# A hybrid decoder layer on eight cores: another order for the projections and the convolution ahead of the attention

## The chip, the cores and the metric

One Trainium2 chip, all 8 cores. Each core takes one of the 8 prompt sequences (2048 tokens, 16 meta tokens in front) and 4 of the 32 samples; the cores don't talk to each other. The metric is the device time in microseconds of the slowest core, the median over runs; lower is better. The engines are TensorE (PE), VectorE (DVE), ScalarE (ACT), GpSimd (POOL) and SyncE (SP, which here only issues DMAs).

## The reference

```python
h = rms_norm(x, norm_mix)                                  # x: 16 meta tokens + 2048, D = 1024
q, k, v, bg, cg, xc, ga, gb = split(h @ w_in)              # 512 x 6, then 1024 x 2
z = q . k / 8 + bias_h                                     # 8 heads of 64, strictly causal
o = sum_s exp(log_sigmoid(z_s) + sum_{s<j<t} log_sigmoid(-z_j)) v_s
u = cg * xc                                                # 512 channels
y_conv = bg * (w0 u[t-2] + w1 u[t-1] + w2 u[t])
x = x + (sigmoid(ga) * (o @ w_att_out) + sigmoid(gb) * (y_conv @ w_conv_out)) @ w_o
x = x + swiglu(rms_norm(x, norm_ffn))                      # d_ff 2816
y = rms_norm(x, norm_final)
```

A sample does the same for one token, whose attention reads 8192 cached keys and values through a page table, and whose convolution reads two stored rows. Outputs are y, k and v of every prompt token and sample, and the last two rows of u.

## The kernel before

**One list gives the order.** Python builds a list `order` of items (`emit`, line 259), and each engine's program walks it once and takes up only what is its own. `whole(key)` (line 270) stands for a group of matmuls into one PSUM bank and its drain, `turn_next` (line 281) for the transposes of one normalised x tile and the request of the x tile two further on. So the list fixes the order on every engine and every DMA queue; semaphores do the rest. Groups take the eight PSUM banks in turn, and a group waits until the one before it on its bank is drained.

**First part** (lines 276 to 323). x arrives in tiles of 128 tokens (three buffers `xt`, SP, line 1496). ACT sums the squares (968), DVE scales (1339), PE transposes (782), DVE writes hT with the norm's weight (1166); tile 16 is the meta tokens and samples (20 rows). After tile 16 and tiles 0 and 1 come k and v of the meta tokens (785), q of them and their transposed keys (790, 794), and qb, the samples' q spread over partitions by a float32 product (802). Then the convolution runs in rounds `ci` of 512 tokens, first ci = 4 for the 20 extra columns. In each round, for each n of four channel blocks, groups cg, xc and bg of 8 matmuls (799) are made, and one x tile is turned. ACT copies cg (1032). DVE multiplies it into xc to give u in `ubuf` (1214). POOL makes w0 u (1415) in one of two `cvt` buffers, DVE adds w1 u (1235) and w2 u (1238) and multiplies with bg (1241). The first group of a round waits until the round's four tiles are turned. The results of rounds 2 and 3 go out to HBM (yspill), as does hT of these rounds (hspill), and the last rows of u (convout). POOL asks for the six 2 MB weights in a row: w_qkv, then w_conv (1384, 1386).

**proj(0)** then makes k, v, q of the first 512 tokens in banks 5 to 7: DVE copies (1184) into one of two staging buffers that SP stores to HBM; POOL casts to bf16 (1399, 1408), PE transposes k (794). v's cast of tile 0 waits for both yspills, whose buffer it overwrites.

**Attention** (lines 435 to 470): 164 steps in four chunks of 512 queries (17, 33, 49, 65 steps). A step is: scores on PE (882), exp (984) and ln (996) on ACT, running sums on DVE (1109, 1111, 1119), two more products on PE (905, 917), exp (1010) on ACT, values on PE (941). Into each step `give` mixes groups of the coming projections (k, v, q) or of the merge (gates and output projections, 822 and 825), and one item of `dec`, the samples' work. This is a chain of two pairs of samples: 64 items K (POOL gathers 512 KB of keys, 1371, multiplies by qb, 1434, and DVE reduces, 1124), a softmax in six items, and 32 items V (two gathers and four matmuls, 810), then odT. The first pair's K, the second pair's K, the first pair's V: all but the last in this order inside the first part and the attention. 16 of the first pair's K stand in rounds 2 and 3 of the convolution, with the first gathers (K0) ahead of the rounds. Before, the 16 + 153 slots up to odT of the first pair are all taken and the last 11 steps carry no such item.

**Behind it** come merge(3) with the first FFN tiles (turn2), each S3 and each output group O taking one item of the second pair's softmax and V, then the gate/up stage of the FFN, which takes the rest of them, and the down projection. The queue of POOL also carries the weights w_m, w_o, w_gu, w_ao and w_d.

Of the kernel before, what the change touches and what calls it, by code (L numbers as in the profile page):

```python
# [13 lines left out]
D = 1024  # L14
T = 2048
NM = 16
# [49 lines left out]
def build_program(cache_rows=NPHYS * 64):  # L66
# [36 lines left out]
    with contextlib.ExitStack() as es:  # L103
# [78 lines left out]
        cgt = [S0.take([128, 512]) for _ in range(2)]  # L182
# [108 lines left out]
        turn_next(3)  # L291
        whole("k", 16)
        emit("kcast", 16)
        whole("v", 16)
        emit("vcast", 16)
        turn_next(1)
        whole("q", 4, 0)
        whole("kt", 16)
        whole("qb", 0)
        emit("K0", 0)  # L300
        turn_next(1)
        held = []
        for ci in (4, 0, 1, 2, 3):
            for n in range(4):
                whole("cg", ci, n)
                whole("xc", ci, n)
                if held:
                    emit("drain", held.pop())
                open_group(("bg", ci, n))
                emit("mm", ("bg", ci, n), 0, 8)  # L310
                held.append(("bg", ci, n))
                if ci < 4:
                    turn_next(1)
                if ci in (2, 3):
                    emit(*dec.pop(0))
                    emit(*dec.pop(0))
                if ci == 3 and n == 0:
                    emit("yspill", 0)
                    emit("hspill", 0)
        emit("drain", held.pop())  # L320
        emit("yspill", 1)
        emit("hspill", 1)
        emit("convout")
# [73 lines left out]
        give(10 ** 6, False)  # L397
        NG = NCH // 2
# [73 lines left out]
        while dec:  # L472
            sample_item(dec.pop(0))
# [21 lines left out]
        dec = [("soft", 1, n) for n in range(6)] + samples_v(1)  # L495
# [117 lines left out]
        x_land = [sem("x_land%d" % i) for i in range(3)]  # L613
# [91 lines left out]
        def pe_program(pe):  # L705
            def inputs(key):
# [14 lines left out]
                elif kd in ("cg", "xc", "bg"):  # L721
                    if key[1] == 4 and key[2] == 0:
                        pe.wait_ge(wc_land[{"bg": 0, "cg": 1, "xc": 2}[kd]], 16)
# [241 lines left out]
        def act_program(act):  # L965
# [47 lines left out]
            cgs = 0  # L1013
            fgs = 0
            act.wait_ge(cf_land, 16)
            for it in order:
                kd = it[0]
                if kd == "x":
                    m = number["norm", it] - 1
                    act.wait_ge(x_land[m % 3], 16 * (m // 3 + 1))  # L1020
# [4 lines left out]
                    norm(xt[m % 3][0:rows_of(it[1]), :], rows_of(it[1]), m, xn[m % 2])  # L1025
                elif kd == "drain" and it[1][0] == "cg":
# [3 lines left out]
                    if cgs >= 2:  # L1030
                        act.wait_ge(drain_sem["u_made"], cgs - 1)
                    act.copy(cgt[cgs % 2][:, 0:n], bank(*key)[:, 0:n]).then_inc(drain_sem["cg_in"], 1)
                    cgs += 1
# [54 lines left out]
        def dve_program(dve):  # L1088
# [32 lines left out]
            def k_reduce(j):  # L1121
                ch = j % NCH
                dve.wait_ge(k_multiplied, j + 1)
# [30 lines left out]
            it_xc = [0]  # L1154

            def drain(key):
# [5 lines left out]
                dve.wait_ge(*done(*key))  # L1162
# [32 lines left out]
                elif kd == "q":  # L1195
                    c, n = key[1:]
                    if c == 4:
# [5 lines left out]
                elif kd == "xc":  # L1203
                    ci, n = key[1:]
                    k = it_xc[0]
                    it_xc[0] += 1
                    dve.wait_ge(*drained("cg", ci, n))
                    cg = cgt[k % 2]
# [6 lines left out]
                elif kd == "bg":  # L1215
                    ci, n = key[1:]
                    m = number["yc_made", key]
                    cv = cvt[(m - 1) % 2]
                    w0, w1, w2 = (cw[:, n * 3 + j:n * 3 + j + 1] for j in range(3))
                    dve.wait_ge(*drained("xc", ci, n))  # L1220
                    if ci == 4:
# [7 lines left out]
                        dve.wait_ge(cv_three, m)  # L1229
                        dve.tensor_tensor(ycE[:, n, :], out[:, NM:NM + ND], cv[:, 0:ND], ALU.mult).then_inc(up, 1)  # L1230
                    else:
# [8 lines left out]
                        dve.wait_ge(cv_three, m)  # L1240
# [128 lines left out]
        def pool_program(pool):  # L1369
# [342 lines left out]
```

## Time and profile before

| what | us |
|---|---|
| median of 3 runs (1820.24 to 1872.52) | 1821.95 |
| the profiled execution | 1801.75 |
| its span, slowest core (cores 1777.0 to 1800.0) | 1800.0 |
| PE busy | 1433.9 (80%) |
| DVE busy | 948.2 (53%) |
| ACT busy | 694.9 (39%) |
| POOL busy | 693.3 (39%) |
| first matmul of the attention's scores | 235.6 |
| granted TensorE clock, mean of the core | 0.913 |

Busy time is what an engine spent inside instructions, so 80% for PE is an average over stages that are limited by different things; the chain that ended last goes by PE for 49%, by DMA for 17%, by DVE for 14%. All times in this text are microseconds from the start of the span of the slowest core. The first part ends at 204.4, proj(0) at 235.6, the attention at about 1072.

### The profile page before, as it was taken

To read this page: it belongs to the slowest core of one execution; us is meant where nothing else is said; L and a number is where in the kernel's file an instruction comes from. 1 tells how busy PE (TensorE), PEld (TensorE's weight loads), DVE (VectorE), ACT (ScalarE), POOL (GpSimd) and SP (SyncE) were. 2 spreads that over 40 slices of the span, in tenths; PEclk is the share of its full clock that TensorE was granted. 3 is DMA by queue.
4 is the path that set the end of the run, shared out by engine and by line. 5 is a ranking of instruction groups with operands and counts; after the bars stand their busy time and mean duration, and the time that the engine had idled before them with its cause. 6 is when DMAs were issued, how large, how long until landed. Compare 5 with 4: busy or idle time off the path is not lost.

```text
span 1800.0 us, 23060 instructions; the slowest of 8 cores (1777.0 to 1800.0 us)
## 1 busy us (share of the span) xinstructions
PE 1433.9 (80%) x6844; PEld 568.9 (32%) x6844; DVE 948.2 (53%) x1521; ACT 694.9 (39%) x839; POOL 693.3 (39%) x536
## 2 busy tenths in 40 slices
PE   2687487887578878887998894774699988899998
PEld 1343132322122222222332232321244443344443
DVE  3578578998558879686455553531122233212122
ACT  1221045665456757575566663300011211211111
POOL 1138558887047767675344401241232000000000
PEclk9798799999878979898999997897899998999999
DMA  9414534443365755566989727579997423233221
GB/s 179 128 59 152 141 113 146 158 146 130 73 144 130 163 140 194 163 162 127 203 145 144 122 88 169 119 153 186 154 165 125 87 97 121 83 71 71 48 94 60
DMA packets 67437, 231.88 MB, mean 129 GB/s; under 512 B 8486, under 2 KB 8742, under 8 KB 62710
## 3 DMA queue, kind: packets, MB, share of 16 engines
q0 software_dynamic: 46224, 164.35, 44.7%
q1 hardware_dynamic: 21094, 66.07, 11.0%
q8 instruction: 60, 0.98, 0.2%
q14 instruction: 59, 0.48, 0.1%
HBM read 299.14 MB, written 28.45 MB: 182 GB/s over the span
## 4 chain that ended last, share of the span: by engine, by line
PE 49%; DMA 17%; DVE 14%; issue 10%; ACT 6%; POOL 2%; SPq 1%; DVEq 0%; ACTq 0%; another core or an unknown queue 0%; POOLq 0%
PE ps L844 16%; PE ps L822 6%; PE ps L849 5%; PE ps L799 4%; DMA arena<-cache_v,arena 4%; DVE arena L1109 3%; DMA arena<-x 3%; DMA arena<-x1s 3%; PE ps L917 3%; DMA arena<-w_m 3%; PE ps L941 2%; PE ps L810 2%; DMA x1s<-arena 2%; DVE arena L1111 2%; PE ps L905 2%
## 5 line engine op out<-in xcount | busy, mean ns | idle before, releaser
L1434 POOL TENSOR_TENSOR arena<-arena 128x1024 f32<-128x1024 f32 x128 | 302.6, 2364 | 133.8 <-DVE arena L1119 73.5
L844 PE MATMUL ps<-arena 128*128 128x512 bf16 (+1 forms) x1760 | 319.1, 338 | 0.0
L1010 ACT ACTIVATE arena<-ps,arena 128x1024 bf16<-128x1024 f32 (+1 forms) x160 | 164.7, 1030 | 188.6 <-PE ps L918 184.7
L822 PE MATMUL ps<-arena 128*128 128x512 bf16 x768 | 206.2, 417 | 39.0 <-DMA arena<-w_m 36.5
L984 ACT ACTIVATE arena<-ps,arena 128x1024 f32<-128x1024 f32 (+1 forms) x160 | 164.7, 1029 | 109.0 <-PE ps L886 67.6
L1371 POOL DMA_INDIRECT arena<-cache_v,arena x128 | 132.3, 1034 | 184.8 <-PE ps L810 157.8
L844 PEld LDWEIGHTS ps<-arena 128*128 128x128 bf16 x1760 | 146.0, 98 | 172.2 <-issue 11.7
L1307 DVE TENSOR_TENSOR arena<-ps,arena 128x512 bf16<-128x512 f32 (+1 forms) x110 | 62.5, 584 | 248.3 <-PE ps L844 248.2
L1076 ACT ACTIVATE arena<-ps 128x512 f32<-128x512 f32 (+1 forms) x110 | 56.5, 513 | 315.3 <-PE ps L844 315.2
L849 PE MATMUL ps<-arena 128*128 128x512 bf16 (+1 forms) x748 | 168.7, 388 | 0.0
L1124 DVE TENSOR_REDUCE arena<-arena 128x16 f32<-128x1024 f32 x128 | 155.2, 1213 | 16.2 <-POOL arena L1434 16.1
L1472 POOL DMA_DIRECT2D arena<-w_gu x22 | 12.0, 545 | 377.0 <-PE ps L844 329.4
L996 ACT ACTIVATE arena<-arena 128x1024 bf16<-128x1024 f32 (+1 forms) x160 | 154.5, 965 | 0.2
L968 ACT ACTIVATE arena<-arena 128x1024 bf16<-128x1024 f32 (+2 forms) x51 | 53.8, 1055 | 260.1 <-DVE arena L1316 88.5
L1371 POOL DMA_INDIRECT arena<-cache_k,arena x128 | 131.2, 1025 | 23.8 <-issue 11.9
L1109 DVE TENSOR_TENSOR arena<-arena 128x512 bf16<-128x512 bf16 x128 | 116.0, 907 | 19.0 <-ACT arena L996 18.7
L822 PEld LDWEIGHTS ps<-arena 128*128 128x128 bf16 x768 | 80.2, 106 | 144.7 <-issue 75.2
L917 PE MATMUL ps<-arena 128*128 128x512 bf16 (+1 forms) x320 | 95.9, 383 | 33.6 <-ACT arena L996 33.6
L810 PE MATMUL ps<-arena 128*16 128x512 bf16 x256 | 68.5, 388 | 54.3 <-DMA arena<-cache_v,arena 49.8
L799 PE MATMUL ps<-arena 128*128 128x512 bf16 (+1 forms) x480 | 96.9, 360 | 18.3 <-DVE arena L1166 11.0
L882 PE MATMUL ps<-arena 64*128 64x512 bf16 (+1 forms) x320 | 91.7, 367 | 22.3 <-ACT arena L1010 15.4
L905 PE MATMUL ps<-arena 128*128 128x512 bf16 (+1 forms) x256 | 72.6, 366 | 42.9 <-DVE arena L1119 42.8
(144 smaller groups left out, 1697.6 us busy)
## 6 DMA issues: line engine op xcount, KB each, us to landing
arena<-w_m POOLq DMA_DIRECT2D x32, 768.0 KB, 9.0
arena<-w_gu POOLq DMA_DIRECT2D x22, 1024.0 KB, 8.1
arena<-x SPq DMA_DIRECT2D x32, 512.0 KB, 5.6
arena<-x1s SPq DMA_DIRECT2D x32, 512.0 KB, 3.8
x1s<-arena SPq DMA_DIRECT2D x16, 512.0 KB, 4.1
y<-arena SPq DMA_DIRECT2D x16, 512.0 KB, 2.7
arena<-w_d POOLq DMA_DIRECT2D x2, 2816.0 KB, 35.8
kp<-arena SPq DMA_DIRECT2D x16, 256.0 KB, 2.5
```

The costliest lines, as they stand in the source:

```text
L799: return pe.matmul(out[:, 0:512 if ci < 4 else NM + ND], w[:, n, nn * 128:(nn + 1) * 128], h_cols(ci, n), start=st, stop=sp_)
L822: return pe.matmul(out, w[:, off + n, :], rhs[:, n, :], start=st, stop=sp_)
L844: return pe.matmul(out[:, 0:nn], w[:, 0 if kd == "fg" else 1, n, (f % 2) * 128:(f % 2) * 128 + 128], h2[:, n, c0:c0 + nn], start=st, stop=sp_)
L849: return pe.matmul(out[0:rows, :], aT[:, n, tl * 128:tl * 128 + rows], wd_t[:, n, hf * 512:(hf + 1) * 512], start=st, stop=sp_)
L917: pe.matmul(Z[:, a, t0:512], ntri_b, sp[:, a, t0:512], start=False, stop=True, skip_group_check=True)
L984: act.activation(e_t[s % 2][:, :, cols(s):512], pz(s)[:, :, cols(s):512], AF.Exp, bias=sbb[:, h:h + 1]).then_inc(e_made, 1)
L996: act.activation(sp_t[s % 2][:, :, cols(s):512], e_t[s % 2][:, :, cols(s):512], AF.Ln, bias=1.0).then_inc(sp_made, 1)
L1010: act.activation(w_t[s % 2][:, :, cols(s):512], pz(s)[:, :, cols(s):512], AF.Exp, bias=sbb[:, h:h + 1]).then_inc(wt_made, 1)
L1109: dve.tensor_tensor(pair_t, sp[:, 0, :], sp[:, 1, :], ALU.add).then_inc(pair_made, 1)
L1124: dve.tensor_reduce(z_t[:, :, ch * TK:(ch + 1) * TK].rearrange("p h t -> p t h"), kch[j % 3].rearrange("p (t h d) -> p t h d", t=TK, h=8), ...
L1371: pool.indirect_dma_start(out=buf, out_offset=None, in_=src, in_offset=bass.IndirectOffsetOnAxis(ap=idxa[:, pr, ch:ch + 1], axis=0),).then ...
L1434: pool.tensor_tensor(k3, k3, qb_t.unsqueeze(1).broadcast_to([128, TK, 512]), ALU.mult).then_inc(k_multiplied, 1)
```

## The change

It does this:
- POOL asks for the convolution's weights ahead of q, k, v.
- x tiles have seven buffers in place of three (three old ones, one in the space of QT, and the three buffers `kch` of the samples' keys), so SP asks for the first seven at once.
- Five tiles are turned first. Each round then makes its four cg groups, its four xc groups and its four bg groups, with a tile turned behind every third group. The 20 extra columns go along with round 0. The meta tokens' k, v, q, kt and qb come after round 1, hspill in round 2, yspill at the end of rounds 2 and 3, convout behind the last xc.
- cg and cvt have four buffers each, one for each n, and buffers of their own for the extra columns. ScalarE, not POOL, makes w0 u. DVE's wait for the bg group stands ahead of the last product only.
- No K stands in the first part: the first gathers come after proj(0), and all 64 + 64 K items go into attention steps. What is left of `dec` at the end goes on into merge(3).

```diff
-        cvt = [R0.take([128, 512]) for _ in range(2)]
+        cvt = [R0.take([128, 512]) for _ in range(2)] + [z_t[:, 4 * i:4 * i + 4, :].rearrange("p a b -> p (a b)") for i in range(2)]
+        cgE = R0.take([128, 4, NM + ND])
+        cvE = R0.take([128, 4, ND])
...
-        xt = [S0.take([128, D]) for _ in range(3)]
+        Q0 = Region(arena, QT.start, QT.end)
+        NX = 7
+        xt = [S0.take([128, D]) for _ in range(3)] + [Q0.take([128, D])] + kch
...
-        turn_next(3)
-        whole("k", 16)
...
-        emit("K0", 0)
-        turn_next(1)
-        held = []
-        for ci in (4, 0, 1, 2, 3):
-            for n in range(4):
-                whole("cg", ci, n)
-                whole("xc", ci, n)
...
-                if ci < 4:
-                    turn_next(1)
-                if ci in (2, 3):
-                    emit(*dec.pop(0))
-                    emit(*dec.pop(0))
...
+        turn_next(5)
+        for ci in range(4):
+            for j, kd in enumerate(("cg", "xc", "bg")):
+                if ci == 0:
+                    for n in range(4):
+                        whole(kd, 4, n)
+                for n in range(4):
+                    whole(kd, ci, n)
+                    if (4 * j + n) % 3 == 2:
+                        turn_next(1)
+                if ci == 3 and kd == "xc":
+                    emit("convout")
+            if ci == 1:
+                whole("k", 16)
+                emit("kcast", 16)
+                whole("v", 16)
+                emit("vcast", 16)
+                whole("q", 4, 0)
+                whole("kt", 16)
+                whole("qb", 0)
+            if ci == 2:
+                emit("hspill", 0)
+                emit("hspill", 1)
+            if ci >= 2:
+                emit("yspill", ci - 2)
...
         fill += proj(0)
         give(10 ** 6, False)
+        emit("K0", 0)
...
-        while dec:
-            sample_item(dec.pop(0))
...
-        dec = [("soft", 1, n) for n in range(6)] + samples_v(1)
+        dec += [("soft", 1, n) for n in range(6)] + samples_v(1)
...
+                elif kd == "drain" and it[1][0] == "xc" and it[1][1] < 4:      # in ScalarE's program
+                    ci, n = it[1][1:]
+                    u0 = 2 + NM + ci * 512
+                    act.wait_ge(*drained("xc", ci, n))
+                    if ci >= 1:
+                        act.wait_ge(*drained("bg", ci - 1, n))
+                    act.mul(cvt[n], ubuf[:, n, u0 - 2:u0 + 510], cw[:, n * 3:n * 3 + 1]).then_inc(cv_one, 1)
...
             for g in (1, 2, 0):
+                pool.dma_start(out=wc_t[g], in_=wconv_in[g]).then_inc(wc_land[g], 16)
+            for g in (1, 2, 0):
                 pool.dma_start(out=wq_t[g], in_=wqkv_in[g]).then_inc(wq_land[g], 16)
-            for g in (1, 2, 0):
-                pool.dma_start(out=wc_t[g], in_=wconv_in[g]).then_inc(wc_land[g], 16)
...
-                    if m >= 3:
-                        sp.wait_ge(scaled, m - 2)
+                    if m >= NX:
+                        sp.wait_ge(scaled, m - NX + 1)
```

## Rows read from the trace of the kernel before

**Rows 1.** Windows, rounds 0, 2, 3: busy us (instructions), clock, DMA share, GB/s.
```profile
core 7: us, PE busy (x) PEld busy (x) DVE busy (x) ACT busy (x) POOL busy (x), PEclk, DMA share, GB/s
68.20:95.30 27.10, 24.59 (x144) 11.98 (x144) 19.96 (x40) 7.77 (x16) 7.15 (x4) 0.93 0.21 74
...
122.20:160.20 38.00, 26.41 (x129) 11.92 (x130) 31.23 (x31) 5.06 (x10) 28.13 (x17) 0.82 0.24 75
160.20:204.40 44.20, 31.04 (x120) 12.63 (x120) 31.54 (x30) 2.35 (x4) 40.46 (x24) 0.80 0.46 151
```

**Rows 2.** Timeline, x tile 3: start us, us, engine line [idle before <-releaser].
```profile
41.36 1.06 ACT L968 ACTIVATE arena<-arena 128x1024 bf16<-128x1024 f32 x1 [6.56 <-DMA arena<-x]
...
45.05 1.20 DVE L1166 TENSOR_TENSOR arena<-ps,arena 128x1024 bf16<-128x1024 bf16 x1
```

**Rows 3.** DMA issues of the first part: count, KB each, median us to landing.
```profile
arena<-w_qkv POOLq DMA_DIRECT2D x3, 1024.0 KB, 23.2
arena<-w_conv POOLq DMA_DIRECT2D x3, 1024.0 KB, 43.0
```

**Rows 4.** Timeline of DVE, one n of round 1.
```profile
106.46 0.69 DVE L1214 TENSOR_TENSOR arena<-ps,arena 128x512 f32<-128x512 f32 x1 [0.33 <-PE ps L799]
107.06 0.74 DVE L1235 SCALAR_TENSOR_TENSOR arena<-arena 128x512 f32<-128x512 f32 x1
107.91 0.99 DVE L1238 SCALAR_TENSOR_TENSOR arena<-arena 128x512 f32<-128x512 f32 x1
...
109.61 1.22 DVE L1166 TENSOR_TENSOR arena<-ps,arena 128x1024 bf16<-128x1024 bf16 x1
...
112.08 0.69 DVE L1214 TENSOR_TENSOR arena<-ps,arena 128x512 f32<-128x512 f32 x1 [0.32 <-PE ps L799]
```

**Rows 5.** The chain that ended last, pieces of round 0: start us, us, what.
```profile
81.13 0.45 PE ps L782 x8
81.58 5.18 PE ps L799 x24
```

**Rows 6.** Timeline of PE, the start of round 1.
```profile
95.35 4.87 PE L799 MATMUL ps<-arena 128*128 128x512 bf16 x14 [2.52 <-DVE arena L1166]
```

**Rows 7.** Groups of instructions, 0 to 235: busy us, mean ns, idle before.
```profile
L1235 DVE SCALAR_TENSOR_TENSOR arena<-arena 128x512 f32<-128x512 f32 x16 | 23.9, 1491 | 0.0
...
L1032 ACT COPY arena<-ps 128x512 f32<-128x512 f32 (+1 forms) x20 | 10.0, 504 | 56.2 <-PE ps L799 54.9 <-DVE arena L1211 1.2
...
L802 PE MATMUL ps<-arena 20*128 20x512 f32 x2 | 2.0, 1122 | 15.3 <-DVE arena L1198 15.3
...
L1227 DVE SCALAR_TENSOR_TENSOR arena<-arena 128x4 f32<-128x4 f32 x4 | 1.1, 264 | 0.4
```

**Rows 8.** Timeline from the convolution's end to the first attention step.
```profile
209.92 0.61 POOL L1408 CAST arena<-arena 128x512 bf16<-128x512 f32 x1 [4.18 <-DMA ysp<-arena]
...
221.36 1.42 DVE L1184 COPY arena<-ps 128x512 f32<-128x512 f32 x2 [11.56 <-DMA kp<-arena]
...
235.64 0.38 PE L882 MATMUL ps<-arena 64*128 64x256 bf16 x2 [0.95 <-DVE arena L1202]
```

**Rows 9.** Windows of the last chunk, line L984 alone: ACT busy (one a step).
```profile
721.00:830.00 109.00, 21.81 (x21) 0.94 0.63 164
830.00:1036.00 206.00, 36.15 (x34) 0.95 0.85 145
1036.00:1072.00 36.00, 9.62 (x9) 1.00 0.35 110
```

**Rows 10.** Groups, DVE L1109, in 721 to 830, then 830 to 1036.
```profile
L1109 DVE TENSOR_TENSOR arena<-arena 128x512 bf16<-128x512 bf16 x17 | 12.9, 756 | 5.4 <-ACT arena L996 5.3
...
L1109 DVE TENSOR_TENSOR arena<-arena 128x512 bf16<-128x512 bf16 x30 | 12.5, 417 | 2.3 <-ACT arena L996 2.3
```

**Rows 11.** Waits, 445 to 510: total us, times, longest.
```profile
PE ps L822 <- DMA arena<-w_m: 23.6, 1, 23.6
```

**Rows 12.** Windows of merge(3), before and in its output groups; columns as Rows 1.
```profile
1079.60:1177.90 98.30, 60.39 (x423) 30.04 (x424) 48.43 (x83) 33.83 (x41) 22.91 (x23) 0.79 0.67 142
1177.90:1212.00 34.10, 25.03 (x97) 7.98 (x98) 7.96 (x12) 0.00 (x0) 13.14 (x14) 0.95 0.77 147
```

More of the change, by code:

```diff
@@ L177, in build_program @@
         ubuf = R0.take([128, 4, 2 + NM + T])
-        cvt = [R0.take([128, 512]) for _ in range(2)]
+        cvt = [R0.take([128, 512]) for _ in range(2)] + [z_t[:, 4 * i:4 * i + 4, :].rearrange("p a b -> p (a b)") for i in range(2)]
+        cgE = R0.take([128, 4, NM + ND])
+        cvE = R0.take([128, 4, ND])
         S0 = Region(arena, OTR.start, GTR.end)
-        xt = [S0.take([128, D]) for _ in range(3)]
+        Q0 = Region(arena, QT.start, QT.end)
+        NX = 7
+        xt = [S0.take([128, D]) for _ in range(3)] + [Q0.take([128, D])] + kch
         xn = [S0.take([128, D], BF16) for _ in range(2)]
-        cgt = [S0.take([128, 512]) for _ in range(2)]
+        cgt = [S0.take([128, 512]) for _ in range(2)] + [Q0.take([128, 512]) for _ in range(2)]
         kT = KV.take([128, 4, T], BF16)
@@ L612, in build_program @@
         cf_land, cb_land, pt_land, ready = sem("cf_land"), sem("cb_land"), sem("pt_land"), sem("ready")
-        x_land = [sem("x_land%d" % i) for i in range(3)]
+        x_land = [sem("x_land%d" % i) for i in range(NX)]
         wq_land = [sem("wq_land%d" % i) for i in range(3)]
@@ L721, in inputs @@
                 elif kd in ("cg", "xc", "bg"):
+                    if key[1] == 4 and key[2] == 0 and kd == "cg":
+                        pe.wait_ge(*drained("turn", 16))
                     if key[1] == 4 and key[2] == 0:
@@ L1024, in act_program @@
                         act.wait_ge(inverted, m - 3)
-                    norm(xt[m % 3][0:rows_of(it[1]), :], rows_of(it[1]), m, xn[m % 2])
+                    norm(xt[m % NX][0:rows_of(it[1]), :], rows_of(it[1]), m, xn[m % 2])
                 elif kd == "drain" and it[1][0] == "cg":
@@ L1029, in act_program @@
                     act.wait_ge(*done(*key))
[L1030 to L1033, printed above, removed]
+                    if 1 <= key[1] < 4:
+                        act.wait_ge(*drained("xc", key[1] - 1, key[2]))
+                    act.copy(cgt[key[2]] if key[1] < 4 else cgE[:, key[2], :],
+                             bank(*key)[:, 0:n]).then_inc(drain_sem["cg_in"], 1)
+                elif kd == "drain" and it[1][0] == "xc" and it[1][1] < 4:
[5 more added lines that the diff above has]
+                    act.mul(cvt[n], ubuf[:, n, u0 - 2:u0 + 510], cw[:, n * 3:n * 3 + 1]).then_inc(cv_one, 1)
                 elif kd == "exp1":
@@ L1122, in k_reduce @@
                 ch = j % NCH
+                if j == 0:
+                    dve.wait_ge(*all_drained("yc_made"))
                 dve.wait_ge(k_multiplied, j + 1)
@@ L1161, in drain @@
                     return
-                dve.wait_ge(*done(*key))
+                if kd != "bg":
+                    dve.wait_ge(*done(*key))
                 if kd == "turn":
@@ L1196, in drain @@
                     c, n = key[1:]
+                    if c == 0 and n == 0:
+                        dve.wait_ge(*all_drained("yc_made"))
+                        dve.wait_ge(scaled, 17)
                     if c == 4:
@@ L1338, in dve_program @@
                     r = inv_root(rows, m)
-                    dve.tensor_scalar(xn[m % 2][0:rows, :], xt[m % 3][0:rows, :], r, None, ALU.mult).then_inc(scaled, 1)
+                    dve.tensor_scalar(xn[m % 2][0:rows, :], xt[m % NX][0:rows, :], r, None, ALU.mult).then_inc(scaled, 1)
                 elif kd == "ft":
@@ L1420, in pool_program @@
                         pool.wait_ge(idx_made, 1)
+                        pool.wait_ge(scaled, 17)
                     else:
```

42 lines of the change are left out of this document (7 added, 35 removed).

## The prediction

> **What bounds the kernel now.** The chain that ended last is spread over TensorE, DMA and VectorE, so no one engine bounds the kernel, and each stage has to be read for itself. The edit touches the stretch ahead of the attention, so next come the windows by round of the convolution. Rounds 0 and 1 (512 tokens, 12 groups of 8 matmuls, 4 tiles turned) start at 68.2 and 95.3 and last 27 us; rounds 2 and 3 last 38.0 and 44.2 us, with PE busy 26 and 31 of them and POOL 28 and 40 [rows 1]. They are the rounds that carry the samples' K items. The first round waits for x: the norm of tile 3 starts when its DMA lands at 41.36, and its turned form is written from 45.05 on [rows 2]; the next x tile comes later still, since SP stands behind the meta tokens' stores when it should ask for it. Meanwhile the q/k/v weights land before the convolution's (medians 23.2 and 43.0 us from issue) [rows 3].
>
> Then the inside of an undisturbed round: VectorE goes from 106.46 to 112.08 for one set of three groups and a turned tile, with 0.32 us idle [rows 4], and PE needs 5.18 us for the 24 matmuls and 0.45 for the tile [rows 5]. PE is the bound by a hair, except at the round's end, where it waits 2.52 us for VectorE to write the last turned tile [rows 6].
>
> **The start: 22 us earlier.** Conv weights now lead the queue and take the places where the q/k/v weights landed, the second of them 23.2 us after its issue [rows 3], well ahead of need. x tile 3 is the last thing wanted. Seven x tiles are now asked for at once, but before, too, at least one was always in flight up to 41.36, so I take that landing over unchanged: turned form ready at 46.3, first full group at 46.3 instead of 68.2. In one place the rule of the Trainium skill (page "DMA: Bandwidth & Descriptors", section "Queues, rings and completion order") bears on this: each DMA engine takes turns between the queues that have work, a packet at a time. By it a longer x queue beside the same weights queue brings no tile sooner, and the start stays at 46.3. If instead the longer queue gave x a larger share, the start could move as far as the weights, about 23 us earlier still; no trace here shows that.
>
> **The rounds: longer than 27, shorter than 38.** The order is now four cg, four xc, four bg groups, with turned tiles behind the 3rd, 6th, 9th and 12th group. PE alone needs 12 x 1.73 + 4 x 0.45 = 22.5, plus about 1.75 for a first group at the lower clock (24 matmuls 5.2 us, the first group after a wait twice as long). But VectorE's bg work (two scalar_tensor_tensor and the product) now all lies at the end. Its pitches, start to start [rows 4]: 0.60 (xc), 0.85 (L1235), 1.70 (L1238 and the product), 2.15 for a turned tile and the next norm (109.61 to 112.08 less the idle). The product by w0 leaves POOL, where it ran beside L1238; L1235, of the same shape, takes 0.74 against its 0.99, so I take 0.25 off and a bg drain is 2.3. PE finishes the fourth xc at 8 x 1.73 + 2 x 0.45 = 14.7; from there VectorE has 0.6, four times 2.3, one turned tile and norm 2.15 and the last turned tile 1.2: the next round starts at 28.0, and with the cold group 29.7. ScalarE's product takes about what its copy takes, 0.5 to 0.6 us [rows 7], four times a round beside 19 us of idle [rows 1]: no cost, and should ScalarE fall behind, each would add itself to the tail, 2.4 us a round.
> Round 0 also has the meta and sample columns, four bg of them in VectorE's tail (four small instructions of up to 0.26 us each [rows 7], every one waiting for the one before: 1.2 in all, my estimate), and 1 us of small matmuls: 35.3. It ends at 81.6. Round 1: 29.7, and then the meta k, v, q, kt, qb moved here. Their 24 matmuls lie in PE's wait; the rest is three copies of 0.6, a cast, eight tiny copies and two float32 products of 1.1 [rows 7], 5.1 on the path: 116.4. Round 2: 29.7, 146.1. Round 3 has no turned tile: 15.6 to the last xc, 0.6 and four times 2.3: 171.5, PE being through 3 us sooner, against 204.4. The 16 K items that left these rounds had also stretched the first scalar_tensor_tensor to a mean of 1.49 us [rows 7] from 0.74 [rows 4].
>
> Here a second rule is weighed. The row shows L1238 at 0.99 us [rows 4] beside POOL's product. The Trainium skill (page "GPSIMD Engine Reference", section "8. Key points") says that GpSimd shares its SBUF interfaces with VectorE and contends with instructions that have two SBUF inputs; L1238 has two and the gone product was GpSimd's, so by the rule the gain ahead of the attention is 42 us; if the 0.99 is its own, it is 38. The same rule speaks against the change further on, where the multiplies go, and there a row gives the price (below).
>
> **The stretch to the first attention step: 9 us shorter.** Before, from 204.4 to 235.6, v's first cast waited 4.18 us for the spill of y, and the third k copy 11.56 us for a store of k, queued behind the spills of h and y and the tiny rows of the conv outputs [rows 8]. Now both h spills and y 0 leave a round earlier, convout half a round; only y 1 (about 4.5 us) still precedes. PE's 8 + 4 groups of 1.73 and transposes are 21.8 us and begin 3 before VectorE's end; the store still costs some 3. I get 193 for the first z, 42.5 before 235.6 [rows 8]. What is late next is v's cast behind y 1. SP's order: x requests, convout, y and h spills stand in it ahead of k's stores; none is later than before. The two first gathers now wait for all kcasts of chunk 0 on POOL; landing 5 us into the first step, no step needs them for its own product, about 1 us.
>
> **The 16 K items in the attention: 12 us back.** One sample item goes with each of 164 steps. In the last chunk (65 steps) the paces are, from the windows with the count of exp1 [rows 9]: 109/21 = 5.19 us with K, 206/34 = 6.06 with V, 36/9 = 4.00 with nothing. After: chunks 0 and 1 have a K in each step as before up to the last two; chunk 2 trades 8 soft steps at its head for 8 soft steps later. Chunk 3 has 36 K, 1 lead and 28 V, none free: 36 x 5.19 + 29 x 6.06 = 362.6, before 351: +11.6. That K's multiply slows the attention's own sum is seen in L1109: 756 ns beside it, 417 without [rows 10]. By the Trainium skill's rule on GpSimd this is to be expected of an instruction with two SBUF inputs; the trace agrees. At the head of chunk 2 PE waits 23.6 us for w_m, behind w_o [rows 11]. K gathers now stand in POOL's queue behind w_o and three w_m, but two are ahead of them, and their steps are frozen by the same landings; bound below 0, above 10, taken +1.
>
> **The rest of the samples: +7.** 4 V and odT of the first pair slide into merge(3), the softmax of the second pair into its output groups, and 28 instead of 23 V into the gate/up stage, where a V costs its 4 matmuls, 0.9: +4.5. The output stretch took 34.1 us with 8 V, PE busy 25.0 [rows 12]; with 4 V but the exposed chain (DVE three passes, exp, two copies, gathers: about 17 before the first V) I get 36. The part before it is 98.3 with PE busy 60, room for 4 V. Bounds: -5 and +16. w_d's long transfer catches the same third f as before.
>
> **Sum.** -42.5 + 11.6 + 1 + 7 = -23 against 1801.75 of the profiled execution (span 1800.0). The median shown is 1822, 20 above it; the difference is carried over: **1799**.
>
> **Rivals.**
> - B, the moved items are hidden: if the steps wait on ScalarE and PE only, K and V in free steps cost nothing, 1822 - 42 = 1780. For it: three ScalarE passes of 21.81/21 = 1.04 make 3.1 us a step already. Against: 5.19 with K, 4.00 without [rows 9]. 0.13.
> - E, the rounds run at PE's pace, 24.3 in place of 29.7 in rounds 1 and 2 and some of it in 0 and 3: 18 more, 1781. For: VectorE idles early in each round. Against: its queue is in order. 0.10.
> - D, x doesn't come as asked: if seven tiles in the queue gain nothing and the weights' new order delays tile 3 so that the first group starts near 68 as before, 22 are missing: 1821. For: x tiles and weights already landed side by side [rows 2, 3]. 0.13.
> - C, slower: the samples' chain, pushed into the last chunk, merge(3) and its output groups, is paced by gathers. There each V with its output group took 34.1/8 = 4.3 us [rows 12]. At 4.3 for each of 16 items it is 69 - 42.5 = +26: 1848. It decides from 42.5/16 = 2.7 us per moved item. Against: most land in steps at 1.2 more. 0.10.
> - A, the sum as it stands, 1784 to 1816: 0.54.
>
> **Numbers.** 1799; the range 1772 to 1830 takes in B, E, D and A's ends and leaves out C and the tails. Two per cent, about what a measurement of this kernel can tell from no change, lies at 1785.5 and 1858: faster 0.27 (B, E and A's lower end), slower 0.06 (C's upper half), same 0.67.
>
> **What the profile after would show.** First full convolution group at 46 to 47 (at 68: D). Rounds near 35, 35, 30, 25; PE waiting some 5 us for L1166's successor at their ends (2 or less: E). L1238's successor at 0.75. First z near 193; no 11 us wait for a store. In the last chunk steps with K at 5.2, V to the end (at 4.0: B). A V wait over 2.7 us each in merge(3) and its outputs: C. Wrong altogether if POOL's K multiply waits for a gather behind w_o longer than PE does for w_m.

## The result, and the profile after

The changed kernel takes **0.983 of the time before** (95% interval 0.980 to 0.985, 1.7% less). The medians, 1821.1 before and 1818.2 us after, hide this, as half of the few runs after were disturbed ones: the other two took 1787 and 1788 us. The forecast was 1799, so the kernel came out about 11 us faster than forecast.

The profiled execution of after took 1787.99 us, 13.8 less than the one of before, which itself was some 20 us quicker than the other runs of before. So the two traces show less of a difference than the runs do, and the first view says why a part of it is missing. Here are the spans and the mean granted clock of every core of after:

```profile
core 0: 1756.9 us, clock 0.927
core 1: 1765.2 us, clock 0.924
...
core 6: 1786.4 us, clock 0.903
core 7: 1778.2 us, clock 0.908
```

Cores 0 and 1 stand apart, at a higher clock and some 10 to 20 us shorter than most others. A window of core 0, and the same of core 7, tell where (columns as in Rows 1):

```profile
210.00:290.00 80.00, 67.70 (x332) 26.11 (x331) 73.32 (x101) 47.97 (x57) 69.37 (x47) 0.98 0.47 151
...
210.00:290.00 80.00, 72.68 (x314) 26.84 (x313) 64.65 (x96) 47.56 (x57) 63.43 (x43) 0.80 0.43 137
```

Here core 7 was granted 0.80 where core 0 had 0.98; cores 2 to 6 had 0.75 to 0.79 there, and all six 0.79 to 0.82 from 160 to 210. In a second profile of the same kernel, taken on another chip beside the experiments (called "the changed kernel again" below), no core was under 0.90 from 160 to 290. Stages are therefore compared with both. The "first exp" is the start of the attention's first exp, 2.0 to 2.1 us behind the first z (its first matmul of scores) that the prediction dates. The table gives medians over the eight cores, and differences between such medians, in us:

| | before | after | changed kernel again |
|---|---|---|---|
| first exp of the attention | 237.1 | 211.4 | 202.8 |
| first exp to last chunk (99 steps) | 479.0 | 480.7 | 478.9 |
| last chunk, to its last exp (64 steps) | 348.5 | 347.7 | 344.2 |
| merge(3), its outputs and the rest | 725.1 | 734.5 | 735.2 |
| end | 1789.7 | 1774.3 | 1761.1 |

So all of the gain lies ahead of the attention; the attention itself costs nothing or gains 4, and what is behind it loses 10. Next, the chain of waits of core 7 through the first two rounds (start, us, what):

```profile
4.77 43.64 DMA arena<-x
48.60 1.16 ACT arena L965 x2
...
51.08 1.23 DVE arena L1170
...
52.45 7.55 PE ps L796 x24
...
73.30 1.74 PE ps L796 x8
...
86.44 0.76 DVE arena L1245
...
87.98 1.22 DVE arena L1170
...
89.33 7.88 PE ps L796 x24
```

Up to 48.6 it is x that is waited for; then come the norm of an x tile and the drain of a turned tile (L1170, which answers to L1166), and the first full group starts at 52.45, 16 us before the 68.20 of [rows 1]. In the round, the chain follows TensorE's 24 + 56 + 56 + 8 matmuls until 75, and from there VectorE, which goes through the small columns, four bg drains and two turned tiles until 89.2. TensorE has finished the round at 78.9 and waits. Its wait for turned tiles from 50 to 156 us (total, times, longest):

```profile
PE ps L796 <- DVE arena L1170: 16.4, 2, 10.4
```

The longer of the two is the one at the end of round 0, the other, 6.0, that of the start; one more, of 7.3, ends at 156, behind round 2. And the windows of core 7, round by round (columns as in Rows 1; the meta tokens' matmuls lie at the end of the second and the head of the third, up to 124.8):

```profile
52.30:89.20 36.90, 26.48 (x192) 13.28 (x192) 22.97 (x53) 11.90 (x27) 0.00 (x0) 0.93 0.37 122
89.20:120.90 31.70, 30.48 (x152) 13.93 (x152) 19.12 (x29) 10.26 (x20) 0.00 (x0) 0.92 0.00 1
120.90:156.30 35.40, 25.63 (x134) 12.02 (x134) 21.89 (x39) 7.54 (x14) 1.19 (x2) 0.90 0.21 63
156.30:184.20 27.90, 27.74 (x105) 11.48 (x106) 11.19 (x17) 5.23 (x8) 0.00 (x0) 0.80 0.16 58
```

The 2.52 us at the end of a round [rows 6] have become 10.4. The first two rounds are longer than the 27.1 of [rows 1]; the last two, 38.0 and 44.2 before, are shorter, and POOL's 28 and 40 us in them are gone.

### The profile page after: what moved, and what is told of

The parts are those of the page before. It is cut to its first block, busy times and chain, and to the rows that moved or that the text cites. A ratio compares the mean times of both kernels' runs of the same rounds, so it can differ in the third digit from the quotient of the medians.

```text
span 1786.4 us, 23067 instructions; the slowest of 8 cores (1756.9 to 1786.4 us)
## 1 busy us (share of the span) xinstructions
PE 1456.5 (82%) x6844; PEld 575.2 (32%) x6844; DVE 930.9 (52%) x1521; ACT 705.5 (39%) x855; POOL 663.5 (37%) x520
## 3 DMA queue, kind: packets, MB, share of 16 engines
q1 hardware_dynamic: 21094, 66.07, 10.6%
## 4 chain that ended last, share of the span: by engine, by line
PE 53%; DMA 16%; DVE 13%; issue 9%; ACT 6%; POOL 2%; DVEq 0%; SPq 0%; ACTq 0%; POOLq 0%
PE ps L841 17%; PE ps L819 6%; PE ps L846 5%; PE ps L796 4%; DMA arena<-cache_v,arena 4%; DMA arena<-w_m 3%; DMA arena<-x 3%; PE ps L914 3%; DVE arena L1112 3%; PE ps L782 3%; PE ps L938 2%; PE ps L807 2%; DMA arena<-x1s 2%; PE ps L879 2%; PE ps L902 2%
## 5 line engine op out<-in xcount | busy, mean ns | idle before, releaser
L841 PE MATMUL ps<-arena 128*128 128x512 bf16 (+1 forms) x1760 | 321.8, 340 | 0.0
L819 PE MATMUL ps<-arena 128*128 128x512 bf16 x768 | 213.4, 428 | 57.7 <-DMA arena<-w_m 51.7
L981 ACT ACTIVATE arena<-ps,arena 128x1024 f32<-128x1024 f32 (+1 forms) x160 | 164.4, 1028 | 122.0 <-PE ps L883 78.9
L846 PE MATMUL ps<-arena 128*128 128x512 bf16 (+1 forms) x748 | 168.8, 388 | 0.0
L914 PE MATMUL ps<-arena 128*128 128x512 bf16 (+1 forms) x320 | 99.9, 398 | 37.5 <-ACT arena L993 37.5
L1112 DVE TENSOR_TENSOR arena<-arena 128x512 bf16<-128x512 bf16 x128 | 120.3, 940 | 16.3 <-ACT arena L993 16.2
L796 PE MATMUL ps<-arena 128*128 128x512 bf16 (+1 forms) x480 | 97.8, 363 | 23.2 <-DVE arena L1170 23.2
L807 PE MATMUL ps<-arena 128*16 128x512 bf16 x256 | 68.9, 392 | 53.5 <-DMA arena<-cache_v,arena 48.6
L846 PEld LDWEIGHTS ps<-arena 128*128 128x128 bf16 (+1 forms) x748 | 73.7, 99 | 91.2 <-issue 8.2
```

Source lines behind the costliest of these rows:

```text
L796: return pe.matmul(out[:, 0:512 if ci < 4 else NM + ND], w[:, n, nn * 128:(nn + 1) * 128], h_cols(ci, n), start=st, stop=sp_)
L819: return pe.matmul(out, w[:, off + n, :], rhs[:, n, :], start=st, stop=sp_)
L841: return pe.matmul(out[:, 0:nn], w[:, 0 if kd == "fg" else 1, n, (f % 2) * 128:(f % 2) * 128 + 128], h2[:, n, c0:c0 + nn], start=st, stop=sp_)
L846: return pe.matmul(out[0:rows, :], aT[:, n, tl * 128:tl * 128 + rows], wd_t[:, n, hf * 512:(hf + 1) * 512], start=st, stop=sp_)
L914: pe.matmul(Z[:, a, t0:512], ntri_b, sp[:, a, t0:512], start=False, stop=True, skip_group_check=True)
L981: act.activation(e_t[s % 2][:, :, cols(s):512], pz(s)[:, :, cols(s):512], AF.Exp, bias=sbb[:, h:h + 1]).then_inc(e_made, 1)
```

## The experiments

The ratios are to the kernel before, of runs on the same chip, with the 95% interval; the changed kernel itself has 0.983 on its first chip and 0.985 on another. "First exp" is the median over the cores.

### Only the samples' keys moved

From the kernel before, nothing is changed but that the first pair's 16 K items leave the convolution; as in the change, the first gathers come after proj(0), and what is left of `dec` goes on into merge(3) (not shown):

```diff
-        emit("K0", 0)
...
-                if ci in (2, 3):
-                    emit(*dec.pop(0))
-                    emit(*dec.pop(0))
...
         give(10 ** 6, False)
+        emit("K0", 0)
```

> The kernel before with one part of the change alone: the 16 K items leave rounds 2 and 3 and go into attention steps, the first gathers come after proj(0), what is left goes into merge(3). Theory (K items stretched the rounds, and in the last chunk they find room): rounds 2 and 3 fall from 38 and 44 us to about 27 and 24, the first attention step comes 25 to 31 us earlier, the last chunk stays near 350 us, the rest costs 5: total 20 to 26 us less, ratio 0.986 to 0.989. Rival 1 (the price in the attention as forecast): the last chunk takes 360 or more and the total gains 10 or less, ratio 0.994 or above. Rival 2 (the clock takes it back): the granted clock falls to 0.81 behind the denser rounds, as in the changed kernel, on most cores.

Measured 0.984 (0.981 to 0.987). It was run once more, beside the changed kernel itself on one chip:

> The kernel before with the K items moved alone, for the comparison with the changed kernel on one chip. Theory: the two are within 3 us of each other, ratio 0.983 to 0.985. Rival: the changed kernel is 5 us or more faster.

> The changed kernel itself, beside the kernel before and beside the next kernels on one chip. Theory (what the K items cost the rounds is the whole gain): ratio 0.983 to 0.985, the same as with the K items moved alone. Rival (the other parts add to it): 3 us or more below the kernel with the K items moved alone. On the clock: if the 0.81 of the first profile belongs to that chip and hour and not to the kernel, it is absent here and the first attention step comes near 203.

Measured 0.982 (0.978 to 0.986) for the keys alone and **0.985 (0.982 to 0.987) for the whole change**; first exp at 202.3 and 202.8. The windows of the keys' move alone in this second run, core 7, rounds 1 to 3:

```profile
95.11:121.98 26.87, 24.35 (x128) 11.60 (x129) 19.95 (x28) 7.75 (x16) 7.44 (x4) 0.94 0.24 79
121.98:148.86 26.88, 24.36 (x129) 11.62 (x129) 19.06 (x25) 5.05 (x10) 7.45 (x4) 0.94 0.00 1
148.86:173.00 24.14, 24.14 (x104) 10.48 (x104) 12.02 (x16) 2.34 (x4) 7.44 (x4) 0.93 0.16 67
```

Without POOL's multiplies every round takes 27, the last one less; nothing else in it had been slow. This edit alone gives the gain of the whole change, within the intervals and at the same first exp. All that the rest of the change does, the 16 us of an earlier start included, comes to nothing.

### Two parts undone that had no effect

x is asked for three tiles ahead, as the tiles' buffers are freed, and not seven:

```diff
-                    if m >= NX:
-                        sp.wait_ge(scaled, m - NX + 1)
+                    if m >= 3:
+                        sp.wait_ge(scaled, m - 2)
```

> The changed kernel, but x tiles are asked for as before, three ahead of the scaling (the seven buffers stay). Theory (seven requests at once share the DMA engines, so the tile that is wanted first lands later): tile 3 is normed near 41 us as in the kernel before, not at 48.6, the first full convolution group starts near 46, not at 52, and the first attention step comes up to 6 us earlier, total 0 to 6 us less than the changed kernel (ratio to before 0.979 to 0.983). Rival (the landing is set by the weights' bytes alone): tile 3 still near 48, no difference. Second rival: later tiles come late in round 0 and the 6 us are lost again there.

Measured 0.986 (0.984 to 0.988). ScalarE's norms on core 7, which start as tiles 2, 3 and 4 land:

```profile
33.32 1.06 ACT L965 ACTIVATE arena<-arena 128x1024 bf16<-128x1024 f32 x1 [5.53 <-DMA arena<-x]
42.03 1.06 ACT L965 ACTIVATE arena<-arena 128x1024 bf16<-128x1024 f32 x1 [7.26 <-DMA arena<-x]
49.61 1.06 ACT L965 ACTIVATE arena<-arena 128x1024 bf16<-128x1024 f32 x1 [6.14 <-DMA arena<-x]
```

After, with seven in the queue, tiles 3 and 4 have theirs at 41.86 and 48.60; before, tile 3 at 41.36 [rows 2]. A longer queue brings no tile sooner.

Then the product by w0 goes back to POOL, in the new order of groups:

```diff
-                    act.mul(cvt[n], ubuf[:, n, u0 - 2:u0 + 510], cw[:, n * 3:n * 3 + 1]).then_inc(cv_one, 1)
+                    pool.tensor_scalar(cvt[n], ubuf[:, n, u0 - 2:u0 + 510], cw[:, n * 3:n * 3 + 1], None,
+                                       ALU.mult).then_inc(cv_one, 1)
```

> The changed kernel, but POOL and not ScalarE makes the product by w0. Theory (VectorE's bg drains are the tail of each round, and POOL beside them slows the second scalar_tensor_tensor from 0.76 to 0.99): bg drain 2.5 instead of 2.3, each round 1 us longer, first attention step 3 to 5 us later, ratio to before 0.984 to 0.986. Rival (the product's engine is of no account, the tail has slack or the clock decides): same rounds, same ratio 0.9826.

Measured 0.983 (0.981 to 0.985), first exp at 202. A row of VectorE at the tail of round 0:

```profile
86.98 0.75 DVE L1238 SCALAR_TENSOR_TENSOR arena<-arena 128x512 f32<-128x512 f32 x1
```

With POOL doing the product the second scalar_tensor_tensor still takes 0.75, not the 0.99 of [rows 4]: in the new order the product is done while the xc groups drain, and no longer lies beside it. What slowed it was the overlap, and the order of groups had already ended that. The other way of ending it does the same: in the old order of groups with the product on ScalarE (the run of the old order below) the mean is 0.75, and in the old order with POOL's product (the keys moved alone) single ones take 0.99.

### The start and the rounds' tail

The x norm is run one turned tile ahead of the turning instead of two:

```diff
-        for m in range(2):
-            emit("x", tiles[m])
-        nx = [2]
+        emit("x", tiles[0])
+        nx = [1]
```

> The changed kernel, with each x tile's norm put one turned tile ahead in the order and not two. Theory (tile 3's turned form is written only after VectorE has scaled tile 4, which stands before it in VectorE's queue and lands 7 to 8 us later): the first full convolution group starts at 46 to 47 and not at 52 to 53, the first attention step comes up to 6 us earlier, total 3 to 6 us less than the changed kernel, unless later x tiles then hold a round up. Rival (the start waits for tile 3 itself or for the weights): start stays at 52.

Measured 0.981 (0.978 to 0.984), first exp 198.6. VectorE and TensorE of core 7:

```profile
45.30 1.22 DVE L1169 TENSOR_TENSOR arena<-ps,arena 128x1024 bf16<-128x1024 bf16 x1 [1.26 <-PE ps L778]
...
46.67 5.71 PE L795 MATMUL ps<-arena 128*128 128x512 bf16 x13 [0.63 <-DVE arena L1169]
```

So the last turned tile, which stood at 51.08 in the changed kernel, can be drained at 45.30 with x landing just as before: it had not been waiting for x tile 3 but, in VectorE's in-order queue, behind the scale of x tile 4.

The turns go behind the 2nd, 4th, 6th and 8th group of a round, not the 3rd, 6th, 9th and 12th, so that none stands at the end of VectorE's tail:

```diff
-                    if (4 * j + n) % 3 == 2:
+                    if 4 * j + n in (1, 3, 5, 7):
```

> The changed kernel with one number changed: the four tiles of a round are turned behind groups 2, 4, 6 and 8 instead of 3, 6, 9 and 12. Theory (each round's first group waits for the last turned tile, which stands behind VectorE's four bg drains): PE's wait at the round's end of about 5 us goes, rounds 1 and 2 go from 35.6 and 31.6 to about 30 and 25, the first attention step comes 10 to 15 us earlier, ratio to before 0.974 to 0.978. Rival 1 (VectorE's whole load sets the rounds): 2 us a round at most. Rival 2 (the clock): the rounds shorten but the granted clock of 0.81 starts earlier and more cores have it, so the total stays at 0.98 or above. Rival 3: in round 0 x tiles are not there yet and PE waits for DMA instead.

Measured **0.975** (0.973 to 0.978), first exp 187.0. TensorE's wait for turned tiles, from 50 to 150 us:

```profile
PE ps L796 <- DVE arena L1170: 7.4, 1, 7.4
```

Only the wait of the start is left; those of 10.4 and 7.3 at the ends of rounds 0 and 2 are gone. The change's tail was the cost.

The two together, and with SP asking for x three items earlier than its place in the order (`range(4) if m == 0 else (m + 3,)`):

> The previous kernel, with the tiles turned behind groups 2, 4, 6 and 8 of a round, and with SP asking for each x tile three items ahead, past the meta tokens' stores. Theory: start 6 us earlier, PE's wait at the rounds' ends gone, and no wait for x in round 2 (about 2 to 5 us in the kernel that only turns early): first attention step at 175 to 180, ratio 0.970 to 0.973. Rival 1: what the first part gains is lost to PE's wait for x in round 0, whose tiles land 7 us apart: first attention step at 185 or later. Rival 2: a lower granted clock takes it.

Measured 0.974 (0.971 to 0.977), first exp again 187.0: not less than by turning early alone. TensorE's greatest wait from 45 to 150 us, and the longest of its five pieces:

```profile
PE ps L778 <- DVE arena L1346: 9.4, 5, 5.1
```
```profile
88.14 0.86 PE L778 MATMUL ps<-arena 128*128 128x128 bf16 x8 [5.10 <-DVE arena L1346]
```

It starts 6 us sooner and then waits 9.4 us for tiles to be scaled (L1346) that it now turns as soon as they come.

Last, on top of that, after asking for the convolution's first weights, POOL holds its later ones and all of w_qkv back until x tile 3 has landed:

```diff
                 pool.dma_start(out=wc_t[g], in_=wconv_in[g]).then_inc(wc_land[g], 16)
+                if g == 1:
+                    pool.wait_ge(x_land[4], 16)
```

> The kernel that turns early and asks ahead, and in which POOL asks for the weights behind the first (cg) only once x tile 3 has landed. Theory (x tiles and weights take turns on the DMA engines, 7 to 8 us for a pair; alone an x tile needs 3 to 4): tile 3 lands near 25 and not at 41, the first full convolution group starts near 30, xc and bg weights land 7 and 14 us later, round 0 waits a little for them, and the first attention step comes 10 to 15 us earlier than without the wait, ratio 0.965 to 0.968. Rival (x tiles don't come faster alone, each waits for something else): tile 3 near 38, no gain or a loss, since the weights come later.

Measured **0.968** (0.965 to 0.972), first exp 171.0, 16 us sooner than without the wait: the best of all. ScalarE on core 7:

```profile
17.74 1.06 ACT L964 ACTIVATE arena<-arena 128x1024 bf16<-128x1024 f32 x1 [7.32 <-DMA arena<-x]
...
19.49 1.06 ACT L964 ACTIVATE arena<-arena 128x1024 bf16<-128x1024 f32 x1 [0.30 <-DMA arena<-x]
...
25.04 1.06 ACT L964 ACTIVATE arena<-arena 128x1024 bf16<-128x1024 f32 x1 [2.03 <-PE ps L778]
```

With the first weights landed and the rest held back, the second x tile is there under 2 us after the first, and from the third on ScalarE waits for TensorE, not for x; beside weights the tiles were 7 to 10 us apart. The full groups start at 33.85. The weights held back are late for no one: up to 200 us TensorE waits for no weight. It was x that the start had waited for.

The old order of groups (cg, xc, bg for each n, the bg drain held back by one, a tile turned behind each) was put back into the changed kernel:

> The changed kernel with one part undone: the rounds go channel block by channel block again (cg, xc, bg of one n, then a turned tile), with the bg drain held back one group as before. Start, buffers, weights' order, ScalarE's product, the meta tokens' place and the samples' items stay. Theory (four bg drains in a row behind the last xc, ahead of the last turned tile, are what lengthens the rounds): start at 52 to 53 as in the changed kernel, rounds of 27 plus 4 for the extra columns and 6 to 8 for the meta tokens' groups, first attention step at 187 to 190 and not at 203, ratio 0.974 to 0.977, the same as turning early gives. Rival (the rounds are long for another reason, such as x tiles landing late or ScalarE's part): rounds 0 and 2 stay at 36 and 31, ratio 0.983 to 0.985.

Measured 0.980 (0.978 to 0.983), first exp 193.2, 10 us better than the changed kernel and 3 to 6 short of what was expected. TensorE's and ScalarE's waits, 45 to 180 us:

```profile
ACT arena L970 <- DMA arena<-x: 15.7, 3, 6.0
...
PE ps L801 <- DVE arena L1175: 10.8, 3, 6.1
```

The tails are 2.35 us again, two of the three waits; the third, 6.1, is at the start, where the drains of the extra columns now stand behind the scale of an x tile that has not landed.

### Where the attention's cost went

The last 16 K items of the first pair are left out of the changed kernel (`dec = [("K", 0, ch) for ch in range(NK0)]`, NK0 = 48; the softmax reads what lay in their columns), so it has as many in the attention as the kernel before:

> The changed kernel with the last 16 K items of the first pair left out (their gathers, multiplies and reductions; the softmax reads what lay in those columns), so that the attention and what follows carry as many items as in the kernel before. Its difference to the changed kernel is the whole price of 16 items moved into the attention. Theory (they found room): the last chunk takes 345 us as before, the part from merge(3) to the first wait for w_d is 3 to 5 us shorter, total 3 to 6 us less, ratio 0.981 to 0.983. Rival (the price as forecast, 19.6 us): ratio 0.974 or below.

Measured 0.980 (0.977 to 0.984). In another set of runs, on another chip, the changed kernel has 0.985, and the intervals overlap. The medians over the cores end at 1760.0 here and 1761.1 there. From first exp to the end it is 1555.6 against 1558.3: **by this pair of profiles the 16 items cost 3 us in all**. The two ratios, 0.980 and 0.985, would make it 7; either is far below the 19.6 forecast. The last chunk, core 7, was cut into windows of 21, 16, 18 and 9 steps; the second and the fourth are shown (one exp1 a step; us, ACT busy, clock, DMA share, GB/s), of before, the changed kernel again, and sixteen fewer:

```profile
830.10:933.10 103.00, 16.97 (x16) 0.92 0.85 156
...
1036.40:1072.00 35.60, 9.62 (x9) 1.00 0.34 110
```
```profile
785.10:878.00 92.90, 16.94 (x16) 0.87 0.62 179
...
980.10:1026.10 46.00, 9.60 (x9) 1.00 1.00 177
```
```profile
787.70:891.90 104.20, 16.94 (x16) 0.90 0.82 157
...
994.90:1030.50 35.60, 9.60 (x9) 1.00 0.31 104
```

The first of each pair holds K items in the changed kernel, V items in the others: 92.9 against 103.0 and 104.2. The other holds V items in the changed kernel and nothing in the others: 46.0 against 35.6. So 10 lost and 10 gained. The other two windows differ by no more than 3.1.

The same windows with all instructions (columns as in Rows 1), of before and then of the changed kernel again, show whose time this is:

```profile
830.10:933.10 103.00, 86.91 (x346) 28.07 (x347) 49.94 (x90) 57.33 (x55) 46.95 (x43) 0.92 0.85 156
1036.40:1072.00 35.60, 33.66 (x147) 11.53 (x148) 20.75 (x45) 27.13 (x27) 0.00 (x0) 1.00 0.34 110
```
```profile
785.10:878.00 92.90, 76.32 (x290) 25.22 (x291) 65.51 (x90) 57.03 (x55) 60.70 (x41) 0.87 0.62 179
980.10:1026.10 46.00, 41.90 (x180) 13.79 (x180) 24.12 (x45) 27.21 (x27) 20.96 (x19) 1.00 1.00 177
```

TensorE is busy 10.6 us less in the first and 8.2 more in the second: a V item brings TensorE four matmuls, a K item none, and most of the difference in time is that.

Is a step with V slow because of its gathers? In the changed kernel the first pair's V items are made without gathers, but for the first six, so their matmuls take old values again:

> The changed kernel with the gathers of the first pair's V left out behind the first six (the matmuls take the old values again). Theory (a step with V is paced by its two gathers, as the DMA share of 0.9 suggests): the 27 V steps at the end of the last chunk fall from 5.4 us to about 4.3, the chunk by 25 to 30 us, ratio 0.966 to 0.970. Rival (paced by PE and ScalarE with the V matmuls in between): 5 us or less over the chunk, ratio 0.98 or above.

Measured 0.979 (0.975 to 0.983). The stretch of V steps on core 0, the changed kernel again and then this one:

```profile
880.00:1025.00 145.00, 129.19 (x533) 42.31 (x542) 75.17 (x138) 91.92 (x88) 70.74 (x67) 0.98 0.94 157
```
```profile
875.00:1015.00 140.00, 129.27 (x539) 42.23 (x538) 75.96 (x137) 92.27 (x88) 16.89 (x19) 0.98 0.32 68
```

The DMA share falls from 0.94 to 0.32 and the time by 5 us in 145. TensorE is busy 129 us of either. V steps go mostly at TensorE's pace, full DMA queues or not.

Behind the attention, TensorE's waits on core 7 in merge(3) and its outputs (total, times, longest), before and the changed kernel again:

```profile
PE ps L822 <- DMA arena<-w_m: 12.7, 3, 6.6
PE ps L782 <- DVE arena L1274: 11.4, 1, 11.4
PE ps L804 <- DVE arena L1139: 9.7, 1, 9.7
PE ps L810 <- DMA arena<-cache_v,arena: 8.9, 7, 2.4
```
```profile
PE ps L819 <- DMA arena<-w_m: 25.5, 3, 17.2
PE ps L807 <- DMA arena<-cache_v,arena: 11.4, 2, 10.5
PE ps L801 <- DVE arena L1144: 3.4, 1, 3.4
```

With V items in the stage's head, the waits for VectorE go and waits for w_m and for the first gathers behind the softmax come in their place. With sixteen items fewer they are nearly those of before (w_m 10.1, VectorE 10.9 and 9.9, gathers 5.1). In sum the waits hardly grow, 50 us before and 53 again; TensorE is also busy some 8 us more, 73.8 of core 7's 111.6 us up to the outputs against 66.1 of 105.9. That the later w_m stand behind gathers in POOL's queue was not tried by itself.

## Why the prediction was right or wrong

The time came near the forecast, faster by less than 2% as forecast; but several terms missed, in both directions. Rival D is out: the first full group starts at 52.4, not near 68.

- **The start (46.3; measured 52.4): wrong, a row misread.** The step took the drain at 45.05 [rows 2] for that of x tile 3. It was tile 2's: tile 3's stands behind tile 4's scale, at 51.08 in the changed kernel. The norm one tile ahead starts the groups at 46.67, so x's landing was right and the reading of the queue wrong. The premise that a longer x queue brings nothing held: tile 3's norm starts at 42.03 with three asked for, at 41.86 with seven. By the Trainium skill (page "DMA: Bandwidth & Descriptors", section "Queues, rings and completion order") a DMA engine takes turns between queues packet by packet; the traces agree, and more so with the weights held back, when a tile follows in 2 us and not in 7 to 10.
- **The rounds (35.3, 34.8, 29.7, 25.4; measured 36.9, 35.6, 31.4, 27.9 on core 7): the mechanism right, the size low by 6.6**, and by 3.5 in the changed kernel again. (Round 0's terms, 29.7 + 4 x 1.2 + 1, give 35.5 and not 35.3.) TensorE's wait at a round's end was put at about 5 us and was 10.4 and 7.3. The second scalar_tensor_tensor took 0.75, as forecast, though not because the product went to ScalarE. What wasn't seen: in round 2 SP stands 5.67 us behind the eight small DMAs of the meta values before it asks for x, and ScalarE and VectorE wait for that tile.
- **To the first z (21.5; measured 25.2 on core 7, 21.8 again): right where the clock stayed up.** TensorE is busy throughout, as forecast, 24.25 of 25.2 us at a clock of 0.81, and 20.89 of 21.8 at 1.00. No 11 us wait for a store was left.
- **First z in all (42.5 earlier; by the medians of the first exp 25.7, and 34.3 again):** short by the three above. On core 7 first z came at 209.4 for a forecast of 193, 6.1, 6.6 and 3.7 late in turn; again at 202.8, of which 6.0 and 3.5 are the start's and the rounds'. The rival E (rounds at TensorE's pace) is wrong for this kernel. Turning early takes TensorE's waits of 10.4 and 7.3 us away, and then the first exp is 16 us sooner.
- **The attention (+11.6 and +1; measured +0.9, and -4.4 again): wrong, in three places.** The sum of 36 K and 29 V counts 65 steps, against 64 in the 351 of before [rows 9]: 6.1 too many. Of the rest, 5.5 by the same paces, 15 K in V's place were worth -13, and came at -10 (92.9 against 103.0 in 16 steps). V in place of nothing was put at 6.06 - 4.00 for each of 9 steps, +18.5, and came at +10.4: at the chunk's end a V step takes 46.0/9 = 5.1 us, not 6.06. The pace by item had been the pace by place as well: K steps took 5.19 early in the chunk and 92.9/16 = 5.8 further on. The rival B (nothing is paid) came near to the measured time in this term, but its reason is wrong: a V step where there was a free one costs 10.4/9 = 1.2 us, which the K in V's place give back.
- **The rest (+7; measured +9.4, and +10.1 again): near in size, but at another place.** The forecast put 4.5 of it into the gate/up stage and 2 into the output groups, and saw room for V items in the part of merge(3) before them. By the medians over the cores, that part, from the last exp to the last matmul of the gates, took 99.7 us before, 108.9 after, 110.2 again and 99.0 with sixteen items fewer; the output groups 34.1, 32.2, 34.0 and 32.8; all behind them 591.3, 593.5, 590.9 and 592.6. So the head of merge(3) paid, and the V items in the gate/up stage cost next to nothing; that the two errors cancelled is luck. The rival C's price of 4.3 us for each item (34.1/8) didn't come: 16 items cost 3 us from first exp to the end.
- **The sum (-23; the medians over the cores give -15.4 in the profile after, -28.6 again).** In the second, 8 us less were won ahead of the attention and 14 less were lost in it and behind it than forecast, which partly cancel; in the first, another 9 went ahead of it, which core 0, whose clock stayed up and whose first exp came at 200.8, doesn't show. By the runs, 0.985 to the kernel before's 1800 is 28 us on the second chip, and 32 on the first. That 1799 stood near is owed in part to this, and so to luck.
- The Trainium skill's rule on GpSimd (page "GPSIMD Engine Reference", section "8. Key points"), by which GpSimd contends with VectorE's instructions of two SBUF inputs: the runs agree, 0.99 us beside POOL's product and 0.75 to 0.77 away from it, on whichever engine the product is.

## What to carry to other kernels

Ahead of a first use that waits for one stream, hold later streams back: here an x tile came 2 us after the one before, beside weights 7 to 10, and a longer queue of requests gave nothing. When work is regrouped, write down each engine's in-order queue to the end of the round and place what the next round waits for (here a turned tile) ahead of the tail; and look what a drain stands behind before taking a time from it. Before pricing an item by the pace of the steps that hold it, compare steps with and without it at the same place.

## What the runs showed of the hardware

- Six of eight cores ran at 0.75 to 0.83 of the clock from 160 to 290 us in one profile of this kernel, while cores 0 and 1, on the same die as cores 2 and 3, had 0.90 to 1.00. In the second profile of the same kernel and in those of the experiments no core was under 0.86 there. In the profile of before all eight were at 0.76 to 0.84 from 160 to 240, rounds 2 and 3 and proj(0), with TensorE busy 31.0 of round 3's 44.2 us, and at 0.95 or more from 240 to 290. On core 7 the lower clock cost the changed kernel 3.4 us between the last round and first z (25.2 against 21.8). What sets it off wasn't settled.
- A DMA share of 0.94 was hardly a bound: at 0.32, with 68 GB/s and not 157, the same steps ran only 5 us in 145 quicker.
- x tiles of 512 KB landed 7 to 10 us apart beside the weights, and one under 2 us behind the other with the weights held back.
